# The second block's first three projections: every other weight chunk multiplied in halves, its low half made by an adding transfer

### What does this kernel compute?

```python
for l in range(DEPTH):
    h = rmsnorm_2(x, g_attn[l])
    proj = jnp.einsum('bsd,dc->bsc', h, w_in[l])         # 256 x 1024 by 1024 x 2304
    qa, ka, va, qb, kb, vb = jnp.split(proj, offs, axis=-1)
    qa = apply_rope_2(rmsnorm_2(qa.reshape(...), qn_a[l]), cos_a, sin_a)
    ...
    ya = windowed_gqa_sink(qa, ka, va, sink[l])
    ...
    yb = diff_attention(qb, kb, vb, lam)
    ...
    x = x + jnp.einsum('bsm,md->bsd', y, w_out[l])
    ...
```

### What was edited?

In projections 0, 1 and 2 of each layer of the second block, the chunks k=2 and k=6 (rows 256 to 511 and 768 to 1023) are multiplied in halves; k=0 and k=4 stay raw. Of each pair the chunk in halves is now first in the list of chunks (`in_pairs`), though TensorE still uses k=0 first. Its low half is made so: ScalarE writes -W rounded into `WL`, then W rounded into `WH`, each a copy of 128x1024; `W`'s slot is then free; GpSimd issues a DMA that reads the same weights from HBM once more and adds them to `WL`. TensorE waits for `WH` and for that transfer. GpSimd makes the halves of HT2's tiles 2, 3 and 6, 7 in the space of HTL.

```diff
+            if who == "dma":
+                return f"low_dma{m % HSLOTS}", 16 * sum(1 for _, w in splits[m % HSLOTS:m + 1:HSLOTS] if w == "dma")
...
+            def declare(name, srcs, k, cols, low="dve"):
                 n = len(chunks)
                 chunks.append((name, srcs, k, cols))
+                if low is not None:
+                    m = split_of[n] = len(splits)
+                    splits.append((n, low))
+                    chunk_release[n] = ("high", high_done(m)) if low == "dma" else low_done(m)
+                return n
+
+            def operands(n):
...
+                m = split_of[n]
+                if splits[m][1] == "dma":
+                    pe.wait_ge(sem["high"], high_done(m))
                 s, v = low_done(m)
                 pe.wait_ge(sem[s], v)
+                return [shaped(w, m % HSLOTS) for w in (WH, WL)]
...
+            def in_pairs(tag, wname, l, K, c0, cols, kstep, added):
+                n = {}
+                for k0 in range(0, K, 2 * kstep):
+                    for k in (k0 + kstep, k0):
+                        n[k] = declare(tag, rows(wname, l, k, kstep, c0, cols), kstep, cols, "dma" if k in added else None)
+                    yield n[k0]
+                    yield n[k0 + kstep]
...
                 for k0 in range(0, K, kstep):
                     src, slot = act, lambda k: k
+                    if added:
+                        n = next(numbers)
+                        if k0 in added:
+                            src, slot = halves, half_slot
+                        w = operands(n)
...
                     return token_steps(("p2", l, j), "w_in_2", l, HT2, KT, 512 * j, 512 if j < 4 else 256, low=None,
-                                       kstep=kstep)
+                                       kstep=kstep, halves=mix_half if j < 3 else None,
+                                       added=(2, 6) if j < 3 else ())
...
                         for i in range(2, 4):
                             raw_T(nrm - 1, i, ("f2d", l - 1) if l else ("ffd", DEPTH - 1))
+                        pe.wait_ge(sem["in2_halves"], 2 * l + 1)
+                        next(steps)
+                        next(steps)
+                        pe.wait_ge(sem["in2_halves"], 2 * l + 2)
...
+            def add_chunk(m):                                    # GpSimd
+                n, _ = splits[m]
+                _, (src,), k, cols = chunks[n]
+                pool.wait_ge(sem["negative"], negative_done(m))
+                dst = WL[:, m % HSLOTS, 0:k * cols].rearrange("p (k n) -> p k n", k=k)
+                pool.dma_start(dst, src, accum_op=ALU.add).then_inc(sem[low_done(m)[0]], 16)
...
             for l in range(DEPTH):                               # GpSimd, second block
+                wait_full(pool, (*(("f2d", l - 1) if l else ("ffd", DEPTH - 1)), *bank_order[-1]))
+                first = split_before["p2", l, 0, TT - 1] - 2
+                for j in (1, 3):
+                    wait_freed(pool, ("hT", nrm, j))
+                    if j == 3:
+                        split_to(first + 1)
+                    signal(halves_of(mix_half, HT2, 2 * j), "in2_halves", 2 * l + 1 + j // 2)
                 norm_rstd(nrm, halves=l > 0)
                 nrm += 1
+                split_to(first + 6)
...
+                    if who == "dma":                             # ScalarE, in split_to
+                        signal(copy(WL[:, m % HSLOTS, 0:width], W[:, n % RSLOTS, 0:width], -1.0), "negative", negative_done(m))
                     signal(copy(WH[:, m % HSLOTS, 0:width], W[:, n % RSLOTS, 0:width]), "high", high_done(m))
...
                     signal(ins, "ssq", nrm + 1)                  # ScalarE, layers of the second block
+                in_base = split_before["p2", l, 0, TT - 1] - 2
+                split_to(in_base + 2)
                 act.wait_ge(sem["rstd"], nrm + 1)
...
                 def take_proj(j):
+                    if j < 2:
+                        split_to(in_base + 2 * j + 4)
```

More of the change, by code:

```diff
@@ L321, in low_done, with negative_done @@
         def low_done(m):
-            who = "dve" if splits[m][1] == "dve" else "pool"
-            return f"low_{who}", sum(1 for _, w in splits[:m + 1] if (w == "dve") == (who == "dve"))
+            who = splits[m][1]
+            if who == "dma":
+                return f"low_dma{m % HSLOTS}", 16 * sum(1 for _, w in splits[m % HSLOTS:m + 1:HSLOTS] if w == "dma")
+            if who == "dve":
+                return "low_dve", sum(1 for _, w in splits[:m + 1] if w == "dve")
+            return "low_pool", sum(1 for _, w in splits[:m + 1] if w in ("pool", "both"))
         def high_done(m):
             return sum(1 for _, w in splits[:m + 1] if w != "both")
+        def negative_done(m):
+            return sum(1 for _, w in splits[:m + 1] if w == "dma")
         @block.tensor
@@ L407, in token_out, with token_steps @@
                     pass
-            def token_steps(tag, wname, l, act, K, c0, cols, low="dve", kstep=2, halves=None):
+            def token_steps(tag, wname, l, act, K, c0, cols, low="dve", kstep=2, halves=None, added=()):
                 ps = [begin(*tag, tt) for tt in range(TT)]
+                if added:
+                    numbers = in_pairs(tag, wname, l, K, c0, cols, kstep, added)
                 for k0 in range(0, K, kstep):
                     src, slot = act, lambda k: k
-                    if halves and k0 // kstep % 2:
+                    if added:
+                        n = next(numbers)
+                        if k0 in added:
+                            src, slot = halves, half_slot
+                        w = operands(n)
+                    elif halves and k0 // kstep % 2:
                         n, w = chunk(tag, rows(wname, l, k0, kstep, c0, cols), kstep, cols, "both")
@@ L1354, in split_to @@
                         both_parts(m)
+                        lows[0] = m + 1
+                    elif splits[m][1] == "dma":
+                        add_chunk(m)
                         lows[0] = m + 1
```

15 lines of the change are left out of this document (7 added, 8 removed).

### What did one profiled run look like?

One profiled execution on the slowest core, in us unless ns is written; L12 is line 12 of the kernel. 1 busy time (PEld: TensorE's weight loads), 2 busy tenths in 40 slices (PEclk: granted clock), 3 DMA queues, 4 the chain that ended last, 5 costly groups with the idle time before them and its releaser, 6 DMA issues.

```text
span 1898.0 us, 27088 instructions
## 1 busy us (share of the span) xinstructions
PE 1798.9 (95%) x10038; PEld 1445.6 (76%) x10038; DVE 1233.6 (65%) x1899; ACT 872.4 (46%) x1417; POOL 264.2 (14%) x266
## 2 busy tenths in 40 slices
PE   7999999989999999999989999998899999989998
PEld 6676676769998866667578998556799864779987
DVE  7996755545666992857455566665677646566775
ACT  4224445454444412345455445335555533555553
POOL 4015542020000003454012000100000000010000
PEclk9999999999999999999999999998999999799999
DMA  6444452445565444444245666431555544135554
GB/s 162 131 129 155 134 174 71 166 117 172 163 189 167 134 126 134 144 142 153 84 142 157 184 189 191 142 101 56 156 178 164 181 145 121 56 115 174 169 184 137
DMA packets 192359, 274.61 MB, mean 145 GB/s; under 512 B 25616, under 2 KB 129540, under 8 KB 192228
## 3 DMA queue, kind: packets, MB, share of 16 engines
q1 hardware_dynamic: 191364, 269.86, 46.3%
q0 software_dynamic: 864, 3.02, 0.5%
HBM read 271.78 MB, written 1.05 MB: 144 GB/s over the span
## 4 chain that ended last, share of the span: by engine, by line
PE 81%; DVE 8%; ACT 5%; issue 2%; SPq 1%; POOL 1%; DMA 0%; DVEq 0%; ACTq 0%; POOLq 0%
PE bank L401 47%; PE bank L399 24%; DVE WL L1175 2%; ACT WH L1462 2%; PE bank L674 2%; PE bank L588 1%; PE bank L596 1%; PE bank L1031 1%; PE bank L875 1%; PE bank L1051 1%; PE bank L490 1%; ACT HTH L1462 1%; DVE bank L2136 1%; DVE HTL L2083 1%; POOL WL L1175 1%
## 5 line engine op out<-in xcount | busy, mean ns | idle before, releaser
L1175 DVE TENSOR_TENSOR WL<-W,WH 128x1024 fp32r<-128x1024 f32 x308 | 377.5, 1226 | 254.0 <-ACT WH L1462 245.2
L1462 ACT ACTIVATE WH<-W 128x1024 fp32r<-128x1024 f32 x332 | 352.3, 1061 | 288.7 <-PE bank L401 255.6
L401 PE MATMUL bank<-HTH,WH 128*128 128x256 f32 x1536 | 439.0, 286 | 19.0 <-DVE WL L1175 8.9
L401 PE MATMUL bank<-HTL,WH 128*128 128x256 f32 x1536 | 435.1, 283 | 0.0
L401 PE MATMUL bank<-HTH,WL 128*128 128x256 f32 x1536 | 435.0, 283 | 0.0
L401 PEld LDWEIGHTS bank<-HTH,WH 128*128 128x128 f32 x1536 | 295.1, 192 | 24.7 <-DVE WL L1175 11.1
L401 PEld LDWEIGHTS bank<-HTL,WH 128*128 128x128 f32 x1536 | 295.3, 192 | 0.2
L401 PEld LDWEIGHTS bank<-HTH,WL 128*128 128x128 f32 x1536 | 295.1, 192 | 0.0
L401 PE MATMUL bank<-WH,HTL 128*128 128x512 f32 x672 | 262.0, 407 | 0.0
L401 PE MATMUL bank<-WH,HTH 128*128 128x512 f32 x480 | 194.7, 406 | 21.1 <-POOL WL L1175 5.7
L401 PE MATMUL bank<-WL,HTH 128*128 128x512 f32 x480 | 189.1, 394 | 0.0
(11 more groups left out here) (405 smaller groups left out, 2481.2 us busy)
## 6 DMA issues: line engine op xcount, KB each, us to landing
W<-in_w_in SPq DMA_DIRECT2D x132, 512.0 KB, 3.7
W<-in_ffn_w_gate_up SPq DMA_DIRECT2D x176, 256.0 KB, 3.4
W<-in_w_up SPq DMA_DIRECT2D x176, 256.0 KB, 3.6
W<-in_ffn_w_down SPq DMA_DIRECT2D x44, 512.0 KB, 4.3
W<-in_w_down SPq DMA_DIRECT2D x44, 512.0 KB, 3.5
W<-in_w_out SPq DMA_DIRECT2D x32, 512.0 KB, 3.4
W<-in_ssm_w_glu SPq DMA_DIRECT2D x16, 512.0 KB, 4.3
W<-in_x_w_kv SPq DMA_DIRECT2D x16, 512.0 KB, 3.7
```

The lines of the kernel that those rows point to most:

```text
L401: m = pe.matmul(out, at_a(a[x]), at_b(b[y]), start=(start and i == 0), stop=(stop and i == 2), skip_group_check=True)
L1175: eng.tensor_tensor(WL[:, m % HSLOTS, 0:width], W[:, n % RSLOTS, 0:width], h, ALU.subtract)\
L1462: copy = lambda dst, src, scale=1.0: act.activation(dst, src, ACT.Copy, scale=scale)
```

### What were the times without the change?

| | us |
|---|---|
| median of 3 runs | 1895.93 |
| lowest and highest | 1893.66 and 1900.63 |
| the profiled execution | 1899.83 |
| its span | 1898.0 |
| TensorE busy | 1798.9 |
| VectorE busy | 1233.6 |
| ScalarE busy | 872.4 |
| GpSimd busy | 264.2 |

### What was predicted before the run?

TensorE, busy 95% of the span, was taken as the bound. Stalls of 16.5 and 8.8 us, plus 4.0 for the clock, less 8.2 saved, gave +21.1 us: forecast 1917.0 us from a 1895.93 us median, range 1904 to 1934.

### Faster or slower?

The edit cost 1.3% of the run time.

The changed kernel is slower: a median of 1921.88 us in 4 runs (1917.13 to 1930.47) against 1898.28 us in 4 runs of the kernel before (1893.66 to 1902.33). The ratio is 1.013 [1.0082, 1.0178]; ratios and their 95% intervals are worked out from all runs, so they differ a little from the ratio of two medians. The profiled execution of after took 1925.12 us with a span of 1923.3, that of before 1899.83 with 1898.0, so the traces differ by 25.3 us.

The account below looks back on a forecast made before the run.

Parts of the forecast that it names:

- The path: Before the first halved chunk: squares, ScalarE's -W copy, GpSimd's issue, transfer; TensorE stalls 16.5 us in layer 0, 8.8 in layer 1.
- the late issue: First adding transfer on GpSimd: issued at 1216.9 and 1553.2, against TensorE's arrival at 1206.58 and 1550.64.
- The transfer: First adding transfer on GpSimd's queue: 6.2 us from issue to landing, with 3.7 us below and 12.4 above.
- The row that I chose: Earlier trace's plain 1024 KB load on GpSimd's queue, 6.2 us, taken for an adding 512 KB transfer reading two streams.
- The clock: TensorE behind each stall: matmuls at half pace lose 2 us a stall, 4 us in all; ends nothing and 4 a stall.
- The saving: Halved chunks on TensorE: 2.75 instead of 3.43 us each, 0.69 saved a chunk, 8.2 us over both layers.
- The later transfers: Adding transfers from the second on: covered by TensorE's other chunks; the last pair costed at nothing, at most 1 us.
- the adding transfers bound the stage: Rival at the projections: transfers of 10 us, one after the other, cost 46 us in both layers, 1963 us; chance 0.13.
- The cheap stalls: Rival: transfer lands in 3.7 us, clock stays, attention's slow stretch falls better; +8.1 us, 1904 us; chance 0.09.
- The sum: Whole kernel: 16.5 + 8.8 for stalls, +4.0 for the clock, -8.2 saved, +21.1 us, 1899.83 to 1920.9.
- the hidden case: Rival, decided by ScalarE's first copies: TensorE never waits and 8.2 us are saved, 1887.7 us; chance 0.04.
- the second rope's cover: VectorE's second rope before projection 2's end: 1.3 us of cover left after a projection 1.4 us shorter.

Follow-up runs that it names:

- experiment 1: Changed kernel with ScalarE's first two pairs of copies moved ahead of the squares, in both layers; 1916.83 us, ratio 1.0125 to the kernel before.
- experiment 7: Changed kernel with SP waiting for the adding transfer's landing before it reloads that slot of W; 1930.38 us, ratio 1.0139 to the kernel before.
- experiment 4: Changed kernel with the adding transfer made a plain one, so the low halves are wrong and only time is meant; 1921.42 us in one run.
- experiment 5: Kernel before with halves in layer 1 alone, in the early order of experiment 2; 1897.02 us, ratio 0.9968 to the kernel before.
- experiment 2: Experiment 1 plus early GpSimd masks and first transfers, and layer 0's third and fourth copy pairs ahead of squares; 1900.19 us, ratio 1.0023 to before.
- experiment 8: Experiment 2 with layer 0's fourth copy pair behind the squares and GpSimd's fourth issue behind the root; 1894.75 us, ratio 0.9987 to the kernel before.
- Experiment 9: Experiment 8 with GpSimd's third issue ahead of the input's second halves; 1892.61 us, ratio 0.9975 to the kernel before.
- experiment 3: Changed kernel with projection 0 all raw, halves only in projections 1 and 2, GpSimd's root first; 1906.23 us, ratio 1.0059 to the kernel before.

### Why was the prediction right, and where it was off?

**The path was right, and so was the late issue.** The -W copy stood behind the squares and GpSimd's halves were ready before it. The issue was put 10.3 us (layer 0) and 2.6 us (layer 1) behind TensorE's arrival; it was 10.74 and 2.99.

**The transfer was the mis-sized term.** 6.2 us was taken, and 8.70 and 8.97 were measured, 5.3 us in both layers. The row that I chose, a plain 1024 KB as two streams, fits an adding transfer with no load of SP's issued behind it: 6.2 us in layer 0 of experiment 1, 6.01 and 5.73 in experiment 7. In layer 1 of experiment 1 it took 6.2 us too, though two loads issued 2.5 us ahead of it still ran beside its first 2 us (362 GB/s from 1562 to 1564). What I left out is what the edit itself sets going: the high copy releases the slot of `W`, and SP starts to load.

SP and the DMA engines of after: SP's issues behind the first high copy, then the stretch of the first transfer.

```profile
1216.50 2.54 SPq L1297 DMA_DIRECT2D W<-in_w_in  x3
...
1216.00:1224.60 8.60, 0.00 (x0) 0.00 (x0) 0.67 (x5) 4.70 (x5) 6.79 (x8) 0.50 0.85 207
```

Three loads begin within 3.1 us of the issue at 1215.98, and the stretch moves 207 GB/s at a DMA share of 0.85. In experiment 7 it is 89 GB/s at 0.57. Per byte an adding transfer holds the engines about twice as long as a plain load: 0.57 for 89 GB/s against 0.53 for 154.

The Trainium skill, DMA: Bandwidth & Descriptors, section Rules for kernel authors, says that an accumulating transfer reads its destination and writes it later, which agrees with that share. The Trainium skill's fit (DMA: Bandwidth & Descriptors, section Anatomy of one DMA), from which the prediction estimated 3.2 us, does not hold here even for the plain transfer: 5.60 us in experiment 4, beside SP's loads; no run has one alone. The measurement decides.

**The clock.** 2 us a stall was taken, 1.85 and 1.58 were lost.

**The saving.** A projection of 12.4 us was forecast by the pace of the earlier trace rows, and 12.4 came. 39.04 us in experiment 5 shows 3.9 of the 4.1 us a layer.

**The later transfers** were covered, as reckoned: after has no other wait in the projections. That the adding transfers bound the stage is refuted for this kernel (0.79 of the DMA engines from 1229 to 1261), though not by much: at 0.96 in experiment 2 one chunk waits 1.95 us. The cheap stalls did not come either: no transfer of after took less than 5.7 us, the clock fell, and the two attentions together are 1.5 us longer than before.

**The sum** was +21.1 and came out at +25.3 between the two traces: transfers +5.3, issue +0.8, clock -0.6, the other stretches -1.6, and 0.3 left over. That the other stretches took something back is luck: it is as much as the feed-forward's difference, which is one of the clock, as told below.

**Two reasons were wrong, though they didn't move the forecast.** First, the hidden case was to decide by one place, ScalarE's first copies. Experiment 1 moves them and takes away 9.1 of 31.4 us. Behind them stand GpSimd's masks and halves, and then some 6 us of transfer. It took three engines' orders to hide the stall (experiments 2, 8 and 9). Second, I wrote that time saved in the projections moves what follows with it, having weighed the second rope's cover and not the first's. The first rope's last step in the kernel before:

```profile
1229.39 0.69 DVE L2673 TENSOR_TENSOR A<-A,TB 128x512 f32<-128x512 f32 x1
```

It ended at 1230.08, its transposes began at 1230.62, so layer 0 had 0.5 us of cover for 2.8 us saved by then. Experiment 9 has its gain there because the root is known 13.3 us after the first raw chunk, where it was 15.5; by its trace that comes of the masks' new place, since ScalarE copies them ahead of the squares and waited for them before. No run moves the masks alone.

**What stays open.** The attention behind the projections differs between traces by more than the 4.1 us that the halves save in a layer: 101.27 to 106.91 us in layer 0, 102.61 to 109.50 in layer 1. The traces show what goes with it, the time that TensorE runs there at the lower level of its clock, 1.2 GHz. A stretch of experiment 2 in layer 0, then the first scores of the second attention in experiment 2 and in the kernel before:

```profile
1288.00:1314.00 26.00, 23.05 (x78) 17.16 (x79) 14.45 (x28) 14.82 (x39) 0.00 (x0) 0.51 0.12 41
...
1287.88 1.50 PE L629 MATMUL bank<-TB 64*128 64x256 f32 x4 [0.41 <-issue]
...
1288.25 1.10 PE L588 MATMUL bank<-TB 64*128 64x256 f32 x4 [0.40 <-issue]
```

Experiment 2 has 26 us at 0.51 and an attention of 106.91 us, the kernel before 12 us at 0.53 and 102.47. Added up from the granted clock of slices of 2 us, an estimate, the attention of layer 1 has 14 us at the lower level where it takes 102.6 us, 17 for 104.0 to 104.2, 27 for 106.2 to 106.6, 31 for 108.3 and 34 for 109.5; layer 0 follows the same order, and the feed-forward takes 197.1 to 197.4 us with none and 198.6 to 198.9 with some 3 us. So a part of what the traces of experiments 5, 8 and 9 gain, 2.3 to 3.9 us in layer 1's attention, goes with the clock and is not shown to come of the edits. What lets it fall sooner in one trace is not shown: behind the same wait of 0.4 us the scores run slow in experiment 2 and at full clock in the kernel before. So single traces are compared by their projections, totals by the ratios.

### What carries over to other kernels?

Cheaper arithmetic that needs a prepared operand is worth only what is left after the first preparation: follow that one back through every engine on its way, and start it ahead of the consumer by the length of its transfer, taken in the company of the loads that the preparation itself sets going. Then look for the next thing that was just in time, here a rope with 0.5 us of cover. And when an early preparation shows no gain, see first whether the moved work itself now stands ahead of something that others wait for.

### What was new about the hardware?

- An adding 512 KB transfer issued by GpSimd took 5.7 to 6.0 us to TensorE without SP's loads beside it (experiment 7) and 8.7 to 9.0 with three of them issued behind it (after); the twelve of after have a median of 8.1 us from issue to landing, and single ones took up to 10.3 (experiment 3). Plain, from the same queue and in the same company, they have 5.4, with 5.60 to TensorE for the first, where SP's plain loads of this size have 3.7.
- GpSimd is held 1.2 to 1.3 us by the issue of an adding transfer and 0.71 to 0.82 by a plain one; 0.9 was taken from the earlier trace rows.
- After 12 to 19 us without matmuls TensorE ran 4.3 to 4.6 us at a granted clock of 0.56 to 0.62 and was at 1.00 from then on.
